# The layout of the output in memory: four quarters of the tokens, each with its feature tiles behind each other

### What does this kernel compute?

```python
def reference(x, ...):
    for i in range(DEPTH):
        mix = token_mixer(x, ...)                          # attention, two head groups
        x = layer_norm(ALPHA * x + mix, ln1_g[i], ln1_b[i])
        x = layer_norm(ALPHA * x + swiglu(x, w_up[i], w_down[i]), ln2_g[i], ln2_b[i])
    return x
```

### What was edited?

The output array of a core changes from `[feature tile, 128, 2048 tokens]` to `[quarter, feature tile, 128, 512 tokens]`. A store writes the same tile; its rows now lie directly behind each other in memory, where they lay 8 KB apart. The host puts the axes back after the run. Both places that store the output are changed.

```diff
-    k.outT_d = dt("outT", [KC, 128, TOK], F32, kind="ExternalOutput").ap()
+    k.outT_d = dt("outT", [4, KC, 128, 512], F32, kind="ExternalOutput").ap()
...
-            c0 = st * TS + hh * 512
-            final.append(S_.dma("sp", k.outT_d[n, :, c0:c0 + 512], z, [bz], [Buf("out%d_%d_%d" % (st, n, hh))], "of", group=outs))
+            final.append(S_.dma("sp", k.outT_d[2 * st + hh, n], z, [bz], [Buf("out%d_%d_%d" % (st, n, hh))], "of", group=outs))
...
-                        final.append(S_.dma("act", k.outT_d[n, :, c0:c0 + 512], z, [bz], [b], "of%d" % (idx % 6)))
+                        final.append(S_.dma("act", k.outT_d[2 * st + hh, n], z, [bz], [b], "of%d" % (idx % 6)))
...
-        oT = res.results[c]["outT"]
+        oT = res.results[c]["outT"].transpose(1, 2, 0, 3)
```

### What did one profiled run look like?

The page is one execution under the profiler, slowest core; times in us unless marked ns, Lnnn a source line. Parts: engine busy times, 40 slices in busy tenths (PEclk is TensorE's granted clock), DMA queues, the critical chain, the costliest instruction groups (busy, mean ns, idle before and its releaser), DMA issues.

```text
span 2766.0 us, 41977 instructions; the slowest of 8 cores (2761.0 to 2766.0 us)
## 1 busy us (share of the span) xinstructions
PE 2720.7 (98%) x14993; PEld 1299.3 (47%) x14993; DVE 1990.8 (72%) x2769; ACT 840.6 (30%) x1226; POOL 556.3 (20%) x579
## 2 busy tenths in 40 slices
PE   8999999999999999999999999999999999999995
PEld 3444444445666444444444444444444444444442
DVE  5866665898888645788766676666998765767767
ACT  0312222787666237333200122111333100221115
POOL 3100000231111658311100111056000000000156
PEclk9999999999999999999999999999999999999998
DMA  9964146756667759799999887888899898555835
GB/s 155 193 118 88 48 86 162 134 113 118 136 146 187 204 145 250 126 153 154 151 170 209 136 121 116 131 226 213 162 166 172 140 196 193 84 84 92 166 134 132
DMA packets 254703, 408.67 MB, mean 148 GB/s; under 512 B 92001, under 2 KB 130017, under 8 KB 253922
## 3 DMA queue, kind: packets, MB, share of 16 engines
q0 software_dynamic: 92336, 193.64, 46.9%
q1 hardware_dynamic: 145458, 176.69, 23.3%
q10 hardware_dynamic: 16704, 35.66, 4.5%
HBM read 492.28 MB, written 104.27 MB: 216 GB/s over the span
## 4 chain that ended last, share of the span: by engine, by line
PE 96%; DVE 2%; issue 1%; DMA 1%; POOL 1%; ACT 0%; DVEq 0%; ACTq 0%; POOLq 0%
PE sp L1586 58%; PE sp L1392 8%; PE sp L640 8%; PE sp L908 8%; PE sp L576 5%; PE sp L522 1%; PE sp L1100 1%; PE sp L1118 1%; PE sp L951 1%; PE sp L977 1%; PE sp L620 1%; DMA arena<-xT 1%; PE sp L661 1%; PE sp L1042 1%; PE sp L1053 0%
## 5 line engine op out<-in xcount | busy, mean ns | idle before, releaser
L1586 PE MATMUL sp<-arena 128*128 128x512 f16 x7408 | 1599.7, 379 | 0.0
L1586 PEld LDWEIGHTS sp<-arena 128*128 128x128 f16 (+1 forms) x7408 | 724.8, 98 | 875.3 <-issue 2.2
L1909 DVE TENSOR_TENSOR arena<-sp,arena 128x512 f32<-128x512 f32 (+1 forms) x348 | 236.7, 689 | 160.8 <-PE sp L1586 144.3
L1995 DVE TENSOR_TENSOR arena<-arena,sp 128x512 f32<-128x512 f32 x256 | 169.4, 684 | 141.6 <-PE sp L1586 141.0
L908 PE MATMUL sp<-arena 128*128 128x512 bf16 x1024 | 236.8, 379 | 1.8 <-DVE arena L356 1.8
L640 PE MATMUL sp<-arena 128*128 128x512 bf16 x1024 | 222.2, 379 | 0.0
L1392 PE MATMUL sp<-arena 128*128 128x512 bf16 x1024 | 221.7, 379 | 0.3 <-DVE arena L1381 0.3
L140 POOL DMA_DIRECT2D arena<-wup x88 | 66.7, 758 | 771.8 <-DVE arena L1599 461.1
L1943 ACT ACTIVATE arena<-sp 128x512 f32<-128x512 f32 x86 | 51.4, 598 | 417.8 <-PE sp L1586 417.8
L363 ACT ACTIVATE arena<-sp,arena 64x512 f32<-64x512 f32 x134 | 91.6, 684 | 267.9 <-PE sp L640 257.0
L1435 POOL TENSOR_TENSOR arena<-arena 128x512 f32<-128x512 f32 x117 | 149.9, 1281 | 114.4 <-DVE arena L1995 76.2
(11 more groups left out here) (156 smaller groups left out, 2601.2 us busy)
## 6 DMA issues: line engine op xcount, KB each, us to landing
arena<-wup POOLq DMA_DIRECT2D x88, 1024.0 KB, 12.4
arena<-wdn POOLq DMA_DIRECT2D x22, 1408.0 KB, 17.7
z2s<-arena SPq DMA_DIRECT2D x39, 512.0 KB, 12.7
arena<-wob SPq DMA_DIRECT2D x32, 512.0 KB, 6.0
arena<-xres SPq DMA_DIRECT2D x32, 512.0 KB, 7.9
x1s<-arena ACTq DMA_DIRECT2D x64, 256.0 KB, 7.2
arena<-z2s SPq DMA_DIRECT2D x29, 512.0 KB, 13.6
arena<-wdb POOLq DMA_DIRECT2D x10, 1408.0 KB, 13.0
```

Source lines behind the costliest of these rows:

```text
L1586: ins = nc.tensor.matmul(bank(k, bk), w, x, start=(first and i == 0), stop=(last and i == len(ws) - 1), skip_group_check=True)
L1909: S_.dve(lambda: nc.vector.tensor_tensor(out=o, in0=a, in1=b, op=op), [ba, bb], [bo])
L1995: S_.dve(lambda: nc.vector.tensor_tensor(out=v, in0=v, in1=o, op=op), [b, bo], [b])
```

### How fast was the old version?

| | |
|---|---|
| time, median of 3 runs | 2768.02 us (2766.91 to 2768.33) |
| the profiled execution, time and span | 2767.09 us, 2766.0 us (slowest core, core 2) |
| spans of the 8 cores | 2764.5, 2761.0, 2766.0, 2762.6, 2764.8, 2761.9, 2764.4, 2764.4 us |
| busy, whole span | TensorE 98%, VectorE 72%, ScalarE 30%, GpSimd 20% |
| moved by the core's DMA engines | 408.67 MB, of which output stores 64 x 256 KB |
| last matmul work, last tile computed, end (core 2) | 2738.2, 2756.1, 2766.0 us |

### Did it help?

Run time stayed within half a per cent, down by 0.21%.

| | before | after |
|---|---|---|
| median of all 17 runs | 2768.33 us | 2762.41 us |
| ratio, 95% interval | | 0.9979 [0.9971, 0.9987] |
| profiled execution: time, span | 2767.09, 2766.0 us | 2762.35, 2761.3 us |
| spans of the 8 cores | 2761.0 to 2766.0 us | 2758.3 to 2761.3 us |

The kernel is 0.21% faster (5.9 us between the medians), with an interval of 0.13% to 0.29%.

The account below looks back on a forecast made before the run. TensorE bounds the stretch of the first 32 stores; only the closing 8.1 us wait can change. One chance in three of about 4 us, otherwise no change, summed to -1 to -2 us: 2766.5 us, range 2761.5 to 2768.8 us.

Parts of the forecast that it names:

- Same packets, no engine work moved: All 64 output stores: still 128 rows of 2 KB on the SBUF side, so same packets and no engine gains or loses work.
- The first 32 stores are worth nothing: Stores issued at 1965 to 2147 us: TensorE bounds that stretch, nothing waits for a store, so faster landings gain nothing.
- Only the wait at the end can change, by at most 6.6 us: Kernel end, 9.4 us after the last issue; with a shortest landing of 2.8 us, at most 6.6 us can be won.
- The odds and the size of the gain: Closing stores: one chance in three of about 4 us less wait, the rest no change; a sum of -1 to -2 us.
- it is only the crowd: Closing stores: slow stretches come from eight cores storing at once, so the backlog stays; no change, given the rest beyond one in three.
- The size within the one in three: Closing stores, if scattered pieces cause the slowness: steady 300 GB/s, 0.87 us a store, final wait about 4 us shorter.
- The strongest way to the other side: Final stores: eight cores' dense pieces meet in one part of memory, 120 GB/s, about 2776 us; slower had chance 0.06.

### Why was the prediction right, and what it had wrong?

**The main cause.** The change makes the kernel 5.9 us faster (2768.33 to 2762.41 us, ratio 0.9979 [0.9971, 0.9987]) because the 32 output stores that close the kernel land faster: the wait for them at the end fell from 4.2 to 8.1 us over the cores to 1.0 to 1.2 us. With only those 32 stores changed and the other 32 as before, the kernel took 2762.1 us, ratio 0.9979 [0.9967, 0.9991], the whole gain. They were slow because a store wrote 128 pieces of 2 KB with 8 KB from one to the next; they need not be dense. With rows padded to 10 KB, and just as scattered, the final wait was 1.0 to 1.2 us and the runs 2761.4 to 2762.6 us. The pad also moved the tiles from 1 MB to 1.25 MB apart; with that alone, and rows of 8 KB, the kernel took 2765.6 us, so a part of the slowness may hang on both distances together.

**Same packets, no engine work moved: right.** The profile after has the same 41977 instructions and 254703 packets.

**The first 32 stores are worth nothing: right.** TensorE bounds that stretch: it was busy for all of the time from 1900 to 2200 us. Left slow (6.1 us to land, the median of the cores' medians), these stores cost nothing in the run that changed the closing stores alone.

**Only the wait at the end can change, by at most 6.6 us: right in the first half.** The measured 5.9 us is under that ceiling, but the ceiling was too low. It came from the shortest landing of before, 2.8 us; a landing now takes 2.0 to 2.3 us at the median. From the last issue to the end the slowest core took 9.4 us before and 2.4 us after, 7.0 us less. That the time stayed inside the range, 2761.5 to 2768.8 us, whose lower end is this ceiling, is in part luck: the fastest run of after took 2760.9 us.

**The odds and the size of the gain: wrong.** This is the step that failed. The prediction saw the rate swing between 115 and 358 GB/s with the DMA engines full, gave one chance in three to the scattered pieces and the rest to eight cores that store at once, and so summed to 1 to 2 us, where 5.9 us came. "Within 0.2%" got 0.81 and "faster by over 0.2%" 0.13; the measured 0.21%, with an interval of 0.13% to 0.29%, lies on the border of the two. The eight cores store at once after the change too, and the rate holds 339 to 391 GB/s whenever the engines are full. The trace of before had only a weak sign against "it is only the crowd": stores issued with none of the core's own ahead of them already took 2.8 to 3.7 us on the slowest core. That they need only 2.1 to 2.3 us was known afterwards, and the other cores stored at the same time.

**The size within the one in three: too small.** It assumed a steady 300 GB/s and 4 us. The measured rate of 350 to 374 GB/s on the slowest core gives 0.70 to 0.75 us for 256 KB, as fast as stores are issued in the burst (one in 0.75 us), and so no backlog at all: the median of the final waits fell by 5.6 us, from 6.7 to 1.1 us.

**The strongest way to the other side, dense pieces that meet in one part of memory: did not happen**, neither with tiles behind each other nor with dense pieces whose tiles stand 1 MB apart (1.0 to 1.2 us of final wait on all cores). A collapse of that size exists, though, in a layout that looks harmless: rows of 8 KB with the quarters rotated from tile to tile took 2796.1 us, the burst ran at about 100 GB/s with full engines, and the final wait was 20.9 to 30.2 us.

**What stays open.** Rows of 8 KB are what the closing stores suffer from, but not in every company alike. With tiles 1.25 MB apart in place of 1 MB the rate still fell to 101 to 153 GB/s on the slowest core, and yet the runs had a median of 2765.6 us, where those of before on that chip had 2768.4 us (ratio 0.9991 [0.9981, 1.0002]). Rows of 4 KB gave a part of the gain (2764.2 us), rows of 16 KB nearly all (2763.4 us, with tiles 2 MB apart). So it is no rule of "the larger the power of two, the worse", and how memory maps these addresses was not found. Whether a core alone on the chip would see it was not tried.

The Trainium skill, "DMA: Bandwidth & Descriptors", section "Latency and other measured facts", reports, for copies between tensors in HBM with 16 KiB per partition, 207 GB/s at a row pitch of 512 KiB, 164 at 2 MiB and 103 at 4 MiB, and 214 GB/s at 4 MiB with 4 KiB of pad. The runs agree on the cure: 2 KB of pad on rows of 8 KB. They show a loss at a pitch that the section does not measure: it is there at 8 KB and nearly gone at 16 KB.

### What carries over to other kernels?

When DMA engines show as full and the GB/s of the same stretch swings by a factor of two or three, the addresses of the store are the first thing to vary; here they alone made the difference, and padding the rows on the memory side is a one-line test. Count the gain only where a landing is waited for: here the stores that close the kernel were worth 5.9 us and the equal number in the middle nothing. That nothing holds only while they stay out of the way of the loads: with the quarters rotated, the stores in the middle slowed the weight loads until TensorE waited 4.3 us. To see whether a slow store is queued or slow by itself, compare landings of stores that stand alone with the same bytes written densely.

### What did the runs show of the hardware?

- The same 128 pieces of 2 KB, written in a burst by all cores, went at 330 to 391 GB/s per core, in the slices with full engines, where they were dense or 10 KB apart, with dips to 93 to 180 GB/s, by core, at 8 KB, and steadily at about 100 GB/s where rows were 8 KB and the quarter changed from store to store. Packets, bytes and DMA engines were the same.
- A store whose outermost dimension in memory was 4 ran on 4 of 16 engines, seen as 4 small packets per store in place of 16, a quarter of the busy share and 102 GB/s. Its closing stores also took 2.4 us to issue at the median, where they took 0.33 us before.
- A store of 256 KB issued outside the burst landed in 2.0 us at the least on every core where it was dense, and in 2.2 to 2.9 us at the least, by core, in the kernel before, with rows of 8 KB.
- With rows of 8 KB and rotated quarters, weight loads of 1 MB that ran beside the stores landed in 20.7 us at the median, where they took 13.9 us before, and TensorE waited 4.3 us for one.
